# Up products by both parts of x in one 512-column matmul, with VectorE adding the halves

### What is the reference?

```python
def swiglu(x, w1, w3, w2):                      # six of these in all, inner width 2816
    return (jax.nn.silu(x @ w1) * (x @ w3)) @ w2

def peer_ffn(xn, w_q, keys1, keys2, u_tab, v_tab):   # 16384 experts, 8 heads, the best 16 of each
    ...
        u = jnp.take(u_tab, ec, axis=0)
        act = jnp.einsum('td,thkd->thk', xc, u).astype(f32)
        hact = (jax.nn.gelu(act, approximate=False) * gc).astype(xc.dtype)
        return jnp.einsum('thk,thkd->td', hact, jnp.take(v_tab, ec, axis=0))
```

### What does the change do?

The upper weights are multiplied by the upper and lower parts of x in one matmul of 512 columns, whose two halves land side by side in one PSUM bank; the lower weights by the upper part of x stay a matmul of 256 columns into the first half. VectorE adds the two halves with a reduction out of PSUM, into the buffers that Silu or Gelu and the multiplication then read. A feed-forward tile now takes two banks (one for each up product) in place of one, and the sum of the first up product has a signal of its own, `up_done`. In the expert layer this applies to the tiles from 36 on; the first 36 are as before.

```diff
--- before.py
+++ after.py
@@ -509,6 +509,25 @@
                 else:
                     release(mm)
 
+        def up_bank(h, j):
+
+            return psum[:, 4 + 2 * (h % 2) + j, :]
+
+        def both_products(pe, b, a, k, signal):
+
+            def upper(**kw):
+                return pe.matmul(b.rearrange("p (a s) -> p a s", a=2), a[0], xpair[:, :, k, :], start=k == 0, **kw)
+
+            def lower():
+                return pe.matmul(b[:, 0:SEQ], a[1], xpair[:, 0, k, :], start=False, stop=False)
+
+            if k < KD - 1:
+                release(upper(stop=False))
+                lower()
+            else:
+                release(lower())
+                upper(stop=True).then_inc(S(signal), 1)
+
         def part(w, c):
 
             return [a[:, c] for a in w]
@@ -752,15 +771,13 @@
 
                 if f + f0 >= 2:
                     pe.wait_ge(S("hid_out"), f0 + f - 1 + (LOOP // 3) * i)
-                b = psum[:, 4 + (f0 + f) % 2, :]
                 for j in range(2):
                     slot = s.slot + up_slot(f) + j
                     w = weights(pe, slot, i)
                     for k in range(KD):
                         x_part(pe, k)
-                        products(pe, b[:, j * SEQ:(j + 1) * SEQ], part(w, slice(k * P, (k + 1) * P)),
-                                 [xpair[:, a, k, :] for a in (0, 1)], k == 0, k == KD - 1,
-                                 "hid_done" if j == 1 and k == KD - 1 else None)
+                        both_products(pe, up_bank(f0 + f, j), part(w, slice(k * P, (k + 1) * P)), k,
+                                      "up_done" if j == 0 else "hid_done")
                     hold(slot)
 
             def down(f, i=0):
@@ -816,6 +833,11 @@
                 pe.wait_ge(S("hid_act"), H0 + f - 1 + step * i)
                 weights(pe, slot, i)
             w = [wpair[:, a, ORDER[slot][1] % PAIRS] for a in (0, 1)]
+            if f >= N0:
+                for k in range(KD):
+                    both_products(pe, psum[:, 4 + f % 2, :], part(w, slice(k * P, (k + 1) * P)), k, "hid_done")
+                hold(slot)
+                return
             for k in ks:
                 x_part(pe, k)
                 products(pe, psum[:, 4 + f % 2, 0:SEQ], part(w, slice(k * P, (k + 1) * P)),
@@ -899,10 +921,8 @@
 
             def step(f, i):
                 i = (LOOP // 3) * i
-                act.wait_ge(S("hid_done"), f0 + f + 1 + i)
-                if f0 + f >= 2:
-                    act.wait_ge(S("hid_out"), f0 + f - 1 + i)
-                act.activation(gated(f0 + f), psum[:, 4 + (f0 + f) % 2, 0:SEQ], ACT.Silu).then_inc(S("hid_act"), 1)
+                act.wait_ge(S("gate_add"), f0 + f + 1 + i)
+                act.activation(gated(f0 + f), gated(f0 + f), ACT.Silu).then_inc(S("hid_act"), 1)
 
             loop_tiles(act, split, name, step)
 
@@ -912,12 +932,20 @@
 
             def step(f, i):
                 i = (LOOP // 3) * i
-                dve.wait_ge(S("hid_act"), f0 + f + 1 + i)
+                h = f0 + f
+                if h >= 2:
+                    dve.wait_ge(S("hid_out"), h - 1 + i)
+                dve.wait_ge(S("up_done"), h + 1 + i)
+                b = up_bank(h, 0)
+                dve.tensor_reduce(gated(h), b.rearrange("p (a s) -> p s a", a=2), AX.X, ALU.add).then_inc(S("gate_add"), 1)
+                dve.wait_ge(S("hid_done"), h + 1 + i)
+                b = up_bank(h, 1)
+                dve.tensor_reduce(whole(h), b.rearrange("p (a s) -> p s a", a=2), AX.X, ALU.add).then_inc(S("up_add"), 1)
+                dve.wait_ge(S("up_add"), h + 1 + i)
+                dve.wait_ge(S("hid_act"), h + 1 + i)
                 if f >= 2:
                     dve.wait_ge(S("down_done"), d0 + f - 1 + i)
-                h = f0 + f
-                dve.tensor_tensor(whole(h), gated(h), psum[:, 4 + h % 2, SEQ:2 * SEQ], ALU.mult)\
-                   .then_inc(S("hid_whole"), 1)
+                dve.tensor_tensor(whole(h), gated(h), whole(h), ALU.mult).then_inc(S("hid_whole"), 1)
                 dve.wait_ge(S("hid_whole"), h + 1 + i)
                 dve_halves(dve, h, whole(h), h + 1 + i)
 
@@ -934,28 +962,22 @@
 
             o = ORDER[STAGES["peer"].slot][1]
 
-            def gelu(f, read, i=0, step=0):
-                act.wait_ge(S("hid_done"), H0 + f + 1 + step * i)
-                if read is not None:
-                    act.wait_ge(S("hid_out"), read)
-                act.activation(gated(f), psum[:, 4 + f % 2, 0:SEQ], ACT.Gelu).then_inc(S("hid_act"), 1)
-
-            def consumed(f):
-
-                return H0 + 2 * (f - 2 - N0) + 1 if f < 2 * N0 + 2 else H0 + f - 1
+            def gelu(f, i=0, step=0):
+                act.wait_ge(S("gate_add"), H0 + f - N0 + 1 + step * i)
+                act.activation(gated(f), gated(f), ACT.Gelu).then_inc(S("hid_act"), 1)
 
             def round3(k, i=0, slots=3):
                 f = N0 + 1 + k
-                gelu(f, consumed(f) + 8 * i if k > 0 else None, i, 4)
+                gelu(f, i, 4)
                 for j in range(slots):
                     split.one(o + N0 + 4 + 3 * k + j, i)
 
             def round2(f, i=0, slots=2):
-                gelu(f + 1, consumed(f + 1) + 6 * i, i, 6)
+                gelu(f + 1, i, 6)
                 for j in range(slots):
                     split.one(o + 4 * N0 + 1 + 2 * (f + 1 - 2 * N0) + j, i)
 
-            gelu(N0, None)
+            gelu(N0)
             split.to(o + N0 + 4)
             for k in range(4):
                 round3(k)
@@ -976,11 +998,24 @@
 
             o = ORDER[STAGES["peer"].slot][1]
 
+            def consumed(f):
+
+                return H0 + 2 * (f - 2 - N0) + 1 if f < 2 * N0 + 2 else H0 + f - 1
+
             def whole_count(k):
                 return H0 + k + 1 + (max(0, k - NA) if k < N0 else NB)
 
             def weight(f):
                 return wexp[:, :, bass.ds(f - NA, 1)].rearrange("p s o -> p (s o)")
+
+            def up_sum(k, i, hi, step):
+
+                f = N0 + k
+                dve.wait_ge(S("hid_done"), H0 + f + 1 + step * i)
+                if k >= 2:
+                    dve.wait_ge(S("hid_out"), consumed(f) + hi * i)
+                dve.tensor_reduce(gated(f), psum[:, 4 + f % 2, :].rearrange("p (a s) -> p s a", a=2), AX.X, ALU.add)\
+                   .then_inc(S("gate_add"), 1)
 
             def fresh_tile(k, h, i, wi, hi, step):
 
@@ -1008,6 +1043,7 @@
 
             def round3(k, i=0):
                 wi = 4 if k + 1 < NA else 8
+                up_sum(k + 1, i, 8, 4)
                 for j in range(2):
                     split.one(o + N0 + 4 + 3 * k + j, i)
                 fresh_tile(k + 1, 2 * k + 2, i, wi, 8, 4)
@@ -1016,9 +1052,12 @@
 
             def round2(f, i=0, slots=2):
                 fresh_tile(f - N0, f, i, 6, 6, 6)
+                if f < NKEY - 1:
+                    up_sum(f + 1 - N0, i, 6, 6)
                 for j in range(slots):
                     split.one(o + 4 * N0 + 1 + 2 * (f + 1 - 2 * N0) + j, i)
 
+            up_sum(0, 0, 0, 0)
             split.to(o + N0 + 4)
             fresh_tile(0, 0, 0, 0, 0, 0)
             early_tile(0, 0, 0)
@@ -1032,6 +1071,7 @@
                     round3(k, i)
             for k in range(N0 - 5, N0 - 1):
                 round3(k)
+            up_sum(N0, 0, 0, 0)
             for j in range(2):
                 split.one(o + N0 + 4 + 3 * (N0 - 1) + j)
             turns = (NKEY - 2 - 2 * N0) // 6
```

### What did one profiled run look like?

How to read it: one execution, slowest core, us unless ns; L and a number is a source line. 1 busy time by engine, 2 the same in 40 slices (tenths; PEclk the granted TensorE clock), 3 DMA queues, 4 the chain that set the end, 5 groups by cost and what they waited for, 6 DMA issues and landing times.

```text
span 3198.4 us, 52697 instructions
## 1 busy us (share of the span) xinstructions
PE 3025.1 (95%) x19072; PEld 2684.0 (84%) x19072; DVE 2012.4 (63%) x3582; ACT 1359.6 (43%) x1984; POOL 182.6 (6%) x195
## 2 busy tenths in 40 slices
PE   6998989899899999999999999998998899999999
PEld 5987777799898799898889877897798888888887
DVE  3564662555656755655755665698589966676665
ACT  3333532444434344444344554554445844433333
POOL 1000000000000000000000000000037800000000
PEclk9999989999999999999999999999999999999999
DMA  8555245355555365555365553541443155555554
GB/s 247 190 166 164 86 150 179 119 186 185 201 184 176 127 230 187 184 186 178 126 205 186 192 170 108 171 133 66 149 153 115 61 172 189 189 182 181 182 178 145
DMA packets 141279, 525.81 MB, mean 164 GB/s; under 512 B 16154, under 2 KB 16154, under 8 KB 138320
## 3 DMA queue, kind: packets, MB, share of 16 engines
q1 hardware_dynamic: 134768, 490.79, 46.9%
q0 software_dynamic: 5520, 30.97, 2.9%
q10 hardware_dynamic: 848, 2.10, 0.2%
HBM read 520.65 MB, written 3.15 MB: 164 GB/s over the span
## 4 chain that ended last, share of the span: by engine, by line
PE 74%; DVE 10%; ACT 3%; issue 2%; DMA 0%; ACTq 0%; DVEq 0%; SPq 0%
PE psum L506 68%; PE psum L1722 2%; DVE wpair L477 1%; PE psum L1906 1%; ACT wpair L474 1%; PE psum L655 1%; PE psum L1707 1%; ACT arena L1295 0%; DVE small L2948 0%; PE psum L1278 0%; DVE arena L2927 0%; PE psum L1254 0%; DVE st L1325 0%; PE psum L1198 0%; DVE xpair L718 0%
## 5 line engine op out<-in xcount | busy, mean ns | idle before, releaser
L477 DVE TENSOR_TENSOR wpair<-ring,wpair 128x1024 fp32r<-128x1024 f32 (+1 forms) x862 | 1044.2, 1220 | 777.1 <-ACT wpair L474 773.3
L506 PE MATMUL psum<-xpair,wpair 128*128 128x256 f32 x11712 | 1480.1, 286 | 23.5 <-DVE wpair L477 13.3
L506 PEld LDWEIGHTS psum<-xpair,wpair 128*128 128x128 f32 x11712 | 1448.5, 193 | 63.5 <-DVE wpair L477 31.2
L474 ACT CAST wpair<-ring 128x1024 fp32r<-128x1024 f32 (+1 forms) x888 | 919.0, 1044 | 852.6 <-PE psum L506 765.4
L506 PE MATMUL psum<-wpair,hpair 128*128 128x512 f32 x3120 | 756.8, 394 | 14.7 <-DVE hpair L930 7.7
L506 PEld LDWEIGHTS psum<-wpair,hpair 128*128 128x128 f32 x3120 | 576.0, 190 | 129.4 <-issue 13.4
L506 PE MATMUL psum<-wpair,xpair 128*128 128x512 f32 (+3 forms) x1728 | 406.4, 394 | 7.6 <-DVE xpair L718 2.4
L506 PEld LDWEIGHTS psum<-wpair,xpair 128*128 128x128 f32 x1728 | 325.1, 195 | 78.0 <-issue 8.7
L905 ACT ACTIVATE small<-psum 128x256 f32<-128x256 f32 x132 | 50.7, 384 | 230.0 <-PE psum L506 230.0
L941 ACT ACTIVATE small<-psum 128x256 f32<-128x256 f32 x92 | 35.4, 384 | 262.3 <-PE psum L506 262.3
L919 DVE TENSOR_TENSOR small<-small,psum 128x256 f32<-128x256 f32 x132 | 55.6, 421 | 137.0 <-ACT small L905 137.0
(11 more groups left out here) (324 smaller groups left out, 1848.3 us busy)
## 6 DMA issues: line engine op xcount, KB each, us to landing
ring<-wstream SPq DMA_DIRECT2D x934, 512.0 KB, 3.4
arena<-rows POOLq DMA_DIRECT2D x18, 1024.0 KB, 5.4
arena<-diag POOLq DMA_DIRECT2D x2, 1728.0 KB, 10.5
tbuf<-arena POOLq DMA_DIRECT2D x1, 2048.0 KB, 46.3
arena<-tbuf POOLq DMA_DIRECT2D x2, 1024.0 KB, 10.0
arena<-x_feat ACTq DMA_DIRECT2D x4, 256.0 KB, 8.5
res<-x_tok ACTq DMA_DIRECT2D x1, 1024.0 KB, 12.8
arena<-mem_feat POOLq DMA_DIRECT2D x1, 1024.0 KB, 5.2
```

The source lines that it names most:

```text
L474: eng.copy(hi, raw).then_inc(S("w_hi"), 1)
L477: eng.tensor_tensor(wpair[:, 1, o % PAIRS, 0:w], raw, hi.bitcast(F32), ALU.subtract)\
L506: mm = pe.matmul(out_, a[i], b[j], start=start and n == 0, stop=stop_ and last)
```

### How fast was the old version?

| what | value |
|---|---|
| time, median of 3 (lowest to highest) | 3200.24 us (3199.4 to 3206.71) |
| profiled execution: its own time, its span | 3200.24 us, 3198.4 us |
| TensorE matmul busy | 3025.1 us (95%) |
| TensorE weight load busy (overlaps matmul) | 2684.0 us (84%) |
| VectorE busy | 2012.4 us (63%) |
| ScalarE busy | 1359.6 us (43%) |
| GpSimd busy | 182.6 us (6%) |
| 256-column matmuls of the products helper (line 506) | 11712, 1480.1 us busy |
| mean granted TensorE clock | 0.974 of full speed |

### What did the forecast say?

TensorE was taken to bound the feed-forward blocks and first 36 expert rounds, the wait through Gelu and split the last 54. Sum: -22 - 3 + 36 + 3 = +14 us, 3213 us, between 3188 and 3234.

### What happened to the run time?

The edit cost 0.71% of the run time.

| | before | after |
|---|---|---|
| time, median of 4 (lowest to highest) | 3201.97 us (3199.40 to 3206.71) | 3224.86 us (3222.79 to 3227.87) |
| ratio to before, 95% interval | | 1.0071 [1.0057, 1.0085] |
| span of the profiled execution | 3198.4 us | 3221.0 us |

The account below looks back on a forecast made before the run.

Parts of the forecast that it names:

- faster rival: 256-column matmuls limited by a lone weight load: pair saves some 22 ns per piece, 3178 us; chance of faster 0.19.
- The late rounds: Last 54 expert rounds: reduction and hand-off add 0.75 us, up product shrinks 0.09 us; +0.66 us each, +36 us.
- the slack: Late rounds: at most 0.1 us between the first VectorE split's end and TensorE's next up product.
- The fear that the reduction's stride would cost more: Reduction ahead of Gelu: if its stride of 256 elements makes it slower than 0.69 us, the loss grows; no size given.
- The saving in the matmuls: Feed-forward blocks, 2112 pieces, -22 us; first 36 expert rounds, 288 pieces, -3 us; about 11 ns saved per piece.
- the six ends and the last tile: Feed-forward reductions fall into VectorE's waits; only the six block ends and the last tile pay, about +3 us.

### Why was the prediction right, and which terms were off?

**The main cause.** In the 54 late rounds, with one up and one down product each, the next up weights are cast only after Gelu, so up product, Gelu, cast, split and next up product form one serial line, and the down product had no slack left to cover more of it. The change puts a VectorE reduction of 0.69 us ahead of Gelu. A late round grew from 5.83 to 6.54 us, and the late rounds with the end of the kernel cost 38.8 us, more than the 16 us gained everywhere else. With these rounds and the last tile put back to the old form the kernel took 3185.4 us against 3201.1 us of before; with all of the change kept, but the next weights cast ahead of Gelu and split ahead of the reduction, it took 3172.0 us. The loss was the place of the reduction in that line, not its work.

**The forecast of a slower kernel, 3213 us between 3188 and 3234, held, and for the reason it gave.** The measured time was 3224.9 us, ratio 1.0071 [1.0057, 1.0085]. The kernel lost 22.9 us where 14 us were forecast: ahead of the late rounds the change gave 16 us in place of 22, and these rounds with the end cost 38.8 us in place of 36. Both misses went the same way, so the range did not hold by errors that cancel. Two slips in the forecast's sums change nothing in this: 3200.24 + 14 us is 3214 us, and 2112 pieces at 22 ns are 46 us, not 50, so that its faster rival would have come to about 3182 us, not 3178.

**The late rounds: +36 us forecast, +38.8 us measured.** The forecast had 0.75 us more line, less 0.09 us of shorter up product: +0.66 us per round; measured, +0.71 us. The line was sized well. From the start of the down product to the next up product it took 2.84 us before and 3.60 us after, 0.76 us more: Gelu starts 0.93 us behind the start of the down product in place of 0.20 us, with a hand-off of 0.04 us where 0.06 us had been estimated, and, not counted, Gelu takes 0.42 us out of SBUF where it took 0.38 us out of PSUM. The up product shrank by only 0.05 us, from 2.98 to 2.93 us. The forecast took the slack as at most 0.1 us and counted none of it; there was none, for with the next weights cast first the old rounds fell from 5.83 to 5.62 us. That the length of the step decides was shown without any changed matmul: a copy of 0.42 us ahead of Gelu in the old kernel made each late round 0.48 us longer.

**The fear that the reduction's stride would cost more did not come true.** It reads pairs 256 elements apart in PSUM and took 681 to 689 ns, as a contiguous reduction of 512 PSUM elements did before (691 ns). The Trainium skill, page VectorE: DVE Perf Modes, section on the TRN2 errata, gives (N + 151) / 0.96 ns for an fp32 tensor_tensor, 691 ns at N = 512. That formula is for another operation, but this reduction of 512 elements comes within 1.5% of it.

**The saving in the matmuls: -25 us forecast, -16 us measured with the block ends; this term was mis-sized.** The step was "three matmuls of 256 columns cost 360 ns, the pair 349 ns", 11 ns for each piece, one of the eight 128-wide parts of an up product's inner dimension. In place the pair took 352 ns (the 16 of a tile 5.63 us), and a feed-forward tile fell from 8.50 to 8.36 us, which is 8.8 ns a piece, or 18.6 us over the 2112 feed-forward pieces in place of 22. The 36 rounds with two down products gave 2.5 us, near the 3 us forecast.

The other part is at the ends and starts of blocks, where 3 us had been set for the six ends and the last tile. TensorE's wait for the split of a tile's hidden values was 7.7 us before and 13.0 us after, in 8 waits each:

```profile
PE psum L506 <- DVE hpair L930: 7.7, 8, 2.7
PE psum L506 <- DVE hpair L958: 13.0, 8, 3.5
```

At each of the six feed-forward ends it grew from 0.42 to 1.04 us, since the last tile of a block now has a reduction between its up product and its last down product; at the last expert tile it grew by 0.75 us. The forecast left out two places. At the first expert tile the wait grew by 0.85 us. And at the start of a block VectorE's reductions delay the next split, TensorE waits 0.35 us for it in five of the blocks, and the way from the first up product to the first down product takes 11.9 to 12.0 us in place of 11.8 us, where two tiles should have saved 0.28 us. So a feed-forward block that nothing else disturbed fell from 188.1 to 186.1 us: 2.1 us in place of 22 x 0.14 = 3.1 us, about 12.5 us for six blocks. The profile after is 13.8 us ahead at the first expert tile; two other profiles with the changed blocks are 11.5 and 10.1 us ahead there, and two with the old blocks differ from the old kernel by +3.4 and -1.4 us, so such a difference between two profiles holds to a few microseconds only. No run isolated the ends and starts.

**The rival that the pair saves 22 ns a piece, because a weight load limits the 256-column matmuls, is out**: 8.8 ns were measured. The Trainium skill, page TensorE: Matmul & The Clock Gate, section "Wait — 56ns, not 53.3ns?", puts the fixed cost of a back-to-back matmul at about 2.5 ns beside its columns. The trace does not show that here, where each matmul comes with a weight load of its own: at a granted clock of 1.00, 120 ns for 256 and 229 ns for 512 columns leave about 11 ns, and merging two matmuls saved 8.8 ns.

**The rival that VectorE's added work slows the late rounds is out**: with the weights cast and split first, VectorE did all of it, was busy 80% of that stretch (176 of 220 us) against 67%, and a round took 5.55 us.

### What carries over to other kernels?

Before a step is put on an engine with idle time, follow what waits behind it: a reduction of 0.69 us on VectorE cost nothing in the rounds with two down products, which together got 2.5 us shorter, and 0.71 us a round where only one down product covered the line. A saving per matmul of a few nanoseconds needs thousands of matmuls to pay for tens of such rounds. When a stage runs in program order on an engine, move the work that the next stage needs (here the cast of the next weights) ahead of the work that must wait, first; that alone was worth 15.2 us in the old kernel, and it turned the change from a loss of 22.9 us into a gain of 13.9 us over the old kernel in the same order.

### What did the runs show of the hardware?

The profile of before shows TensorE (the first busy time) busy without a wait in the late rounds, and still they were held by the serial line: with the weights cast first a round fell from 5.83 to 5.62 us.

```profile
2900.00:3150.00 250.00, 249.95 (x1546) 216.63 (x1546) 156.41 (x215) 97.07 (x129) 0.00 (x0) 1.00 0.55 180
```

A matmul of 512 columns is recorded as about 0.39 us long while the next starts 0.23 us after it, so a gap of 0.1 us between products lies hidden under the recorded end of the last matmul: the next up product started 2.84 us after the down product, and 2.74 us after it with the weights cast first. The Trainium skill, page Perfetto Trace Analysis, section Tensor Engine Instruction (MATMUL, LD_WEIGHTS), says that a matmul's end in a trace is estimated, not observed. No row here shows the real end; the rows show only that the recorded one lies 0.16 us behind the start of the next matmul. The wait showed as idle time only when it grew: 0.42 us with the copy, 0.70 us with the reduction. The distance between the starts of products, set against the feed-forward tiles, where no wait stands between the products, showed it from the start: 5.82 us a round against 24 x 120 ns + 12 x 229 ns = 5.63 us at their rates.
